# Hybrid pooling / gated-MLP encoder on eight cores: the conv branch's mean and variance taken with the data as the stationary side, and the weight casts of later layers moved

**Profiler page.** The page is one execution under the profiler, slowest core; times in us unless marked ns, Lnnn a source line. Parts: engine busy times, 40 slices in busy tenths (PEclk is TensorE's granted clock), DMA queues, the critical chain, the costliest instruction groups (busy, mean ns, idle before and its releaser), DMA issues.

```text
span 4178.2 us, 69102 instructions; the slowest of 8 cores (4153.4 to 4178.2 us)
## 1 busy us (share of the span) xinstructions
PE 3951.4 (95%) x23704; PEld 2156.6 (52%) x23704; DVE 2348.8 (56%) x3502; ACT 1254.9 (30%) x2360; POOL 1096.1 (26%) x1581
## 2 busy tenths in 40 slices
PE   4899999999798998999999999999998999999998
PEld 2445455645454545555555454555555555555554
DVE  2475666687354361726275665658772727272726
ACT  2223232222141413323333232323223242323232
POOL 2242414032214141122222414131331313122202
PEclk9999999999999999999999999989999999999999
DMA  8958595557759678474849655644558665748462
GB/s 206 206 165 166 133 171 139 142 160 174 220 136 200 177 151 219 119 237 121 240 114 184 147 131 134 149 131 147 159 168 226 172 192 148 216 111 242 135 200 81
DMA packets 421898, 696.53 MB, mean 167 GB/s; under 512 B 212210, under 2 KB 306290, under 8 KB 380596
## 3 DMA queue, kind: packets, MB, share of 16 engines
q1 hardware_dynamic: 193748, 515.44, 39.7%
q0 software_dynamic: 135648, 159.59, 22.7%
q10 hardware_dynamic: 92160, 17.08, 2.3%
HBM read 647.16 MB, written 156.70 MB: 192 GB/s over the span
## 4 chain that ended last, share of the span: by engine, by line
PE 81%; DMA 8%; ACT 2%; DVE 2%; issue 2%; POOL 2%; ACTq 1%; SPq 1%; DVEq 0%; POOLq 0%
PE ps L716 51%; PE ps L757 20%; PE ps L772 5%; DMA U<-zd 3%; PE ps L900 3%; DMA zd<-concat 2%; ACTq L1075 1%; DMA xb<-xin 1%; PE ps L916 1%; ACT U L1089 1%; PE ps L880 1%; POOL rbuf L1463 1%; DMA rbuf<-w_out 1%; DVE U L1244 1%; PE ps L912 0%
## 5 line engine op out<-in xcount | busy, mean ns | idle before, releaser
L716 PE MATMUL ps<-xT,wbuf 128*128 128x384 bf16 (+4 forms) x14208 | 2542.3, 340 | 97.5 <-DVE xT L1161 40.6
L716 PEld LDWEIGHTS ps<-xT,wbuf 128*128 128x128 bf16 x14208 | 1380.9, 98 | 1204.8 <-issue 130.2
L757 PE MATMUL ps<-wout_bf,concat 128*128 128x512 bf16 (+1 forms) x4192 | 912.6, 380 | 9.6 <-DVE concat L1259 9.6
L757 PEld LDWEIGHTS ps<-wout_bf,concat 128*128 128x128 bf16 (+1 forms) x4192 | 410.7, 98 | 506.7 <-issue 16.7
L946 ACT ACTIVATE rbuf<-rbuf,mvt 128x1024 f32<-128x1024 f32 (+1 forms) x131 | 150.4, 1148 | 945.7 <-POOL mvt L1460 553.0
L1306 DVE SCALAR_TENSOR_TENSOR concat<-U,ps 128x384 bf16<-128x384 bf16 (+1 forms) x168 | 90.1, 566 | 525.7 <-ACT U L1041 426.4
L1463 POOL TENSOR_TENSOR rbuf<-rbuf,lnb 128x1024 f32<-128x1024 f32 (+1 forms) x131 | 308.6, 2356 | 202.4 <-ACT rbuf L946 189.9
L1399 POOL DMA_DIRECT2D xb<-xs_a x260 | 140.1, 547 | 577.4 <-DVE xT L1161 531.6
L1176 DVE SCALAR_TENSOR_TENSOR rbuf<-rbuf,ps 128x512 f32<-128x512 f32 x262 | 172.1, 675 | 189.4 <-PE ps L757 112.5
L900 PE MATMUL ps<-U 128*128 128x112 bf16 (+1 forms) x3200 | 176.9, 219 | 81.3 <-DMA U<-zd 71.1
L1198 DVE TENSOR_TENSOR U<-ps,U 128x384 bf16<-128x384 f32 (+3 forms) x160 | 94.1, 593 | 280.5 <-PE ps L716 248.7
(11 more groups left out here) (92 smaller groups left out, 3031.2 us busy)
## 6 DMA issues: line engine op xcount, KB each, us to landing
wbuf<-wu_s SPq DMA_DIRECT2D x232, 1024.0 KB, 6.2
U<-wc_s SPq DMA_DIRECT2D x80, 1280.0 KB, 9.6
xs_a<-rbuf POOLq DMA_DIRECT2D x260, 128.0 KB, 2.4
rbuf<-xs_a SPq DMA_DIRECT2D x520, 64.0 KB, 4.6
wu_s<-w_o POOLq DMA_DIRECT2D x96, 256.0 KB, 10.6
wc_s<-U SPq DMA_DIRECT2D x64, 320.0 KB, 3.8
rbuf<-xin SPq DMA_DIRECT2D x33, 512.0 KB, 7.6
xb<-xs_a POOLq DMA_DIRECT2D x260, 64.0 KB, 5.9
```

The costliest lines, as they stand in the source:

```text
L716: i = e.matmul(bank(b)[:, 0:n], lhsT=wbuf[:, slot, kc, c0:c0 + 128], rhs=a, start=kc == 0, stop=kc == 7)
L757: i = e.matmul(bank(b)[0:n, 0:512], lhsT=concat[:, kq, c0:c0 + n], rhs=wout[:, kq, h * 512:(h + 1) * 512], start=kq == first, stop=kq == last)
```

**Old kernel.**

| | before |
|---|---|
| time, median of 3 runs | 4183.2 us |
| profiled execution: its time, its span | 4179.83 us, 4178.2 us |
| TensorE matmul busy | 3951.4 us (95%) |
| VectorE busy | 2348.8 us (56%) |
| ScalarE busy | 1254.9 us (30%) |
| GpSimd busy | 1096.1 us (26%) |
| chain that ended last | PE 81%, DMA 8%, ACT 2%, DVE 2%, issue 2%, POOL 2% |
| granted TensorE clock, mean of a core | 0.977 to 0.980 of full |

**Reference program.**

```python
def sgu_conformer_layer(x, ...):                      # odd layers
    u, v, gc, a, bglu, gd = split_cols(x @ w_in, [1024] * 6)
    v = layer_norm(v, sgu_ln_g, sgu_ln_b)             # branch C
    ...                                               # ws = masked sgu_w, per block of 128 positions
    yc = u * sv * jax.nn.silu(gc)
    z = a * jax.nn.sigmoid(bglu)                      # branch D
    z = causal_depthwise_conv(z, dconv_w, dconv_b)    # 31 taps
    z = jax.nn.silu(layer_norm(z, dnorm_g, dnorm_b))  # mean, variance over 1024 channels
    yd = z * jax.nn.silu(gd)
    return jnp.concatenate([yc, yd], axis=-1) @ w_out
```

**Modification.** The sums are taken with the data as the stationary side: for each 128 positions, eight weight loads of the data and eight products with one column of ones, for the values and for their squares. The mean and variance then lie with positions on the partitions, as a few columns. VectorE makes the mean and variance + eps, GpSimd the power -0.5, and SyncE writes both to DRAM (`statd`) and loads them back spread over all 128 partitions; ScalarE's square root and VectorE's reciprocal over the full rows are gone. The sums move behind the first tile of the second `g` unit, and the steps are spread otherwise over the `c` units. The casts of the list `bg` no longer ride on the output tiles of odd stages but, one for each half unit, in the `c` units; the `a` units of even stages have none, so the `b` units have more; the casts of `urgent` no longer lie in the `d` units. The mask of the spatial weights is made two units ahead of its product. In the very first stage, GpSimd casts units 1 and 2 instead of ScalarE.

```diff
@@ -283,6 +283,8 @@
             if s == 3 and q == 1:
                 self.add("oload", l // 2)
             if s == 3 and q == 4:
+                self.add("omask", l // 2)
+            if s == 3 and q == 6:
                 self.add("oset", l // 2)
             if s == 0 and l > 0 and q == 2:
                 self.add("lnload", l)
@@ -306,7 +308,6 @@
             j = self.next_unit()
             self.add("a", k, g, j)
             self.load_unit(j + 3)
-            self.tick()
 
     def wc(self, k, q):
         i = SEQ[k][0] // 2
@@ -343,7 +344,6 @@
                 if q >= 2:
                     self.cv(k, q - 2)
                 self.add("zR", k, q)
-            self.ticks(self.urgent, 2)
             if s == 0 and u == 1:
                 self.add("lnload", l)
         j0, j1 = self.next_unit(), self.next_unit()
@@ -359,7 +359,7 @@
         self.add("vend", k, j0, j1)
         self.load_unit(j0 + 3)
         self.load_unit(j1 + 3)
-        self.ticks(self.urgent, 2)
+        self.ticks(self.urgent, 3)
         j = self.next_unit()
         for c in range(4):
             self.add("g", k, 0, c, j)
@@ -367,25 +367,30 @@
                 self.add("sqr", k, 2 * c + 2)
                 self.add("sqr", k, 2 * c + 3)
         self.load_unit(j + 3)
-        self.ticks(self.urgent, 2)
-        self.add("stat", k)
-        self.add("fin1", k)
-        self.add("fin2", k)
+        self.ticks(self.urgent, 3)
         j = self.next_unit()
         for c in range(4):
             self.add("g", k, 1, c, j)
             if c == 0:
+                self.add("stat", k)
+                self.add("fin1", k)
+                self.add("fin2", k)
+            if c == 2:
                 self.add("fin3", k)
-            if c >= 2:
-                self.add("step", k, c - 2)
+            if c == 3:
+                self.add("step", k, 0)
         self.load_unit(j + 3)
+        self.ticks(self.urgent, 4)
         self.preload(k)
         for u in range(4):
             j = self.next_unit()
             for qq in range(2):
-                self.add("step", k, 2 * u + qq + 2)
+                n = 2 * u + qq
+                for c in ((1,), (2,), (3,), (4,), (5,), (6,), (7, 8), (9,))[n]:
+                    self.add("step", k, c)
                 self.c(k, u, qq, j)
-            self.ticks(self.urgent, 2)
+                self.ticks(self.bg, 1)
+            self.ticks(self.urgent, (3, 3, 0, 0)[u])
 
     def t_one(self, k, idx):
         self.add("T", k, idx)
@@ -397,8 +402,6 @@
         if idx + RB - 1 < len(subs):
             self.rload(kp, idx + RB - 1)
         self.add("o", kp, idx)
-        if SEQ[kp][0] % 2 == 1:
-            self.ticks(self.bg, 2)
 
     def build(self):
         for idx in range(4):
@@ -446,7 +449,7 @@
             if (l, s) == (2, 0):
                 self.bg += self.lcast(3) + self.taps(1)
             self.quota = -(-len(self.bg) // (5 - s))
-            self.pace = max(1, -(-self.quota // 12))
+            self.pace = max(1, -(-self.quota // 8))
             if l % 2 == 0:
                 self.even(k)
             else:
...
@@ -733,7 +741,7 @@
         def unit_ready(k, j, whole=True):
             l, _ = SEQ[k]
             if j < 8:
-                by = ac if j < 3 else po
+                by = ac if j == 0 else po
                 pe.wait_ge(by, by.at("wcp", j, 3))
             else:
                 pe.wait_ge(w_in[j % 3], w_in[j % 3].at("w", j))
@@ -903,18 +911,16 @@
             elif what == "stat":
                 _, k = ev
                 _, Wo, _, _ = odd_dims(*SEQ[k])
-                H = Wo // 2
-                for h in range(2):
-                    b1 = take(ac, "mean", k, h)
-                    b2 = take(dv, "var", k, h)
+                b = take(dv, "var", k)
+                for c in range(Wo // 128):
                     for q in range(8):
                         pe.wait_ge(cz_in[q % 2], cz_in[q % 2].at("cz", k, q))
-                        i = e.matmul(bank(b1)[:, 0:H], lhsT=onesB, rhs=concat[:, 8 + q, h * H:(h + 1) * H], start=q == 0, stop=q == 7)
-                    i.then_inc(mm.sem, mm.up("mean", k, h))
-                    pe.wait_ge(ac, ac.at("sq", k, 7))
+                        i = e.matmul(bank(b)[:, c:c + 1], lhsT=concat[:, 8 + q, c * 128:(c + 1) * 128], rhs=onesB[:, 0:1], start=q == 0, stop=q == 7)
+                pe.wait_ge(ac, ac.at("sq", k, 7))
+                for c in range(Wo // 128):
                     for q in range(8):
-                        i = e.matmul(bank(b2)[:, 0:H], lhsT=onesB, rhs=sqb[q][:, h * H:(h + 1) * H], start=q == 0, stop=q == 7)
-                    i.then_inc(mm.sem, mm.up("var", k, h))
+                        i = e.matmul(bank(b)[:, 8 + c:9 + c], lhsT=sqb[q][:, c * 128:(c + 1) * 128], rhs=onesB[:, 0:1], start=q == 0, stop=q == 7)
+                i.then_inc(mm.sem, mm.up("var", k))
 
     def scalar(e):
         act = Eng(e)
...
@@ -1087,22 +1093,6 @@
                 if q >= 5:
                     act.wait_ge(mm, mm.at("cv", k, 7))
                 e.activation(out=sqb[q][:, 0:Wo], in_=concat[:, 8 + q, 0:Wo], func=AF.Square, bias=dbc[:, q:q + 1]).then_inc(ac.sem, ac.up("sq", k, q))
-            elif what == "fin1":
-                k = ev[1]
-                _, Wo, _, _ = odd_dims(*SEQ[k])
-                H = Wo // 2
-                act.wait_ge(mm, mm.at("var", k, 1))
-                for h in range(2):
-                    sl = slice(h * H, (h + 1) * H)
-                    b = bank(banks["mean", k, h])[:, 0:H]
-                    e.activation(out=dd[0][:, sl], in_=b, func=AF.Square, scale=1.0 / 1024.0).then_inc(ac.sem, ac.up("m2", k, h))
-                    e.activation(out=ssum[:, sl], in_=b, func=AF.Copy, scale=1.0 / 1024.0).then_inc(ac.sem, ac.up("mean", k, h))
-            elif what == "fin2":
-                k = ev[1]
-                _, Wo, _, _ = odd_dims(*SEQ[k])
-                act.wait_ge(dv, dv.at("var", k, 1))
-                act.wait_ge(po, po.at("ones"))
-                e.activation(out=ssq[:, 0:Wo], in_=ssq[:, 0:Wo], func=AF.Sqrt, bias=smalls[:, 1:2]).then_inc(ac.sem, ac.up("sd", k))
             elif what == "step":
                 _, k, c = ev
                 i_ = SEQ[k][0] // 2
@@ -1277,7 +1267,7 @@
                     t = wcl[:, (n * PER + g) * LAGS * PH:(n * PER + g + 1) * LAGS * PH].rearrange("p (d f) -> p d f", d=LAGS)
                     e.tensor_tensor(out=w, in0=rep[:].unsqueeze(1).unsqueeze(3).to_broadcast([128, LAGS, GC, PH]),
                                     in1=t.unsqueeze(2).to_broadcast([128, LAGS, GC, PH]), op=ALU.mult).then_inc(dv.sem, dv.up("band", i_, n))
-            elif what == "oset":
+            elif what == "omask":
                 i_ = ev[1]
                 for n in (0, 3):
                     dve.wait_ge(set_in[n], set_in[n].at("set", i_))
@@ -1286,6 +1276,8 @@
                     e.tensor_tensor(out=a, in0=a, in1=maskT, op=ALU.mult).then_inc(dv.sem, dv.up())
                 dve.wait_ge(dv, dv.n)
                 e.tensor_copy(out=wsT[:].rearrange("p h n -> p (h n)"), in_=wsf).then_inc(dv.sem, dv.up("mask", i_))
+            elif what == "oset":
+                i_ = ev[1]
                 dve.wait_ge(mm, mm.at("dbm", i_))
                 e.tensor_scalar(out=dbm[:], in0=bank(banks["dbm", i_])[:, 0:1], scalar1=-1.0 / 1024.0, scalar2=None, op0=ALU.mult).then_inc(dv.sem, dv.up("dbm", i_))
                 dve.wait_ge(dv, dv.n)
@@ -1335,24 +1327,23 @@
                     dv.mark("blockend", k)
             elif what == "fin1":
                 k = ev[1]
-                _, Wo, _, _ = odd_dims(*SEQ[k])
-                H = Wo // 2
-                for h in range(2):
-                    sl = slice(h * H, (h + 1) * H)
-                    dve.wait_ge(mm, mm.at("var", k, 1))
-                    dve.wait_ge(ac, ac.at("m2", k, h))
-                    e.scalar_tensor_tensor(out=ssq[:, sl], in0=bank(banks["var", k, h])[:, 0:H], scalar=1.0 / 1024.0, in1=dd[0][:, sl], op0=ALU.mult, op1=ALU.subtract).then_inc(dv.sem, dv.up("var", k, h))
-            elif what == "fin3":
-                k = ev[1]
-                _, Wo, _, _ = odd_dims(*SEQ[k])
-                dve.wait_ge(ac, ac.at("sd", k))
-                e.reciprocal(out=ssq[:, 0:Wo], in_=ssq[:, 0:Wo]).then_inc(dv.sem, dv.up("rstd", k))
+                nch = odd_dims(*SEQ[k])[1] // 128
+                p = bank(banks["var", k])
+                dve.wait_ge(mm, mm.at("var", k))
+                dve.wait_ge(st_out, st_out.n)
+                e.tensor_scalar(out=toks[:, 0, 0:nch], in0=p[:, 0:nch], scalar1=1.0 / 1024.0, scalar2=None, op0=ALU.mult).then_inc(dv.sem, dv.up("mean", k))
+                e.tensor_scalar(out=toks[:, 1, 0:nch], in0=p[:, 8:8 + nch], scalar1=1.0 / 1024.0, scalar2=EPS, op0=ALU.mult, op1=ALU.add).then_inc(dv.sem, dv.up("var", k))
+                dve.wait_ge(dv, dv.n)
+                e.tensor_tensor(out=toks[:, 2, 0:nch], in0=toks[:, 0, 0:nch], in1=toks[:, 0, 0:nch], op=ALU.mult).then_inc(dv.sem, dv.up())
```

(34 more changed lines are left out.)

**Predicted.** It took TensorE to bound the kernel, with its idle time what counts. From 4183 us it took 12 (squares), 38 and 12 (casts) and 8 (mask), added 15 (trip): 4128, predicted as 4130 us, range 4090 to 4180.

**Outcome.** The edit cost 3.5% of the run time.

The changed kernel is slower: the ratio to the kernel before is 1.0353, with a 95% interval of 1.0299 to 1.0408. The runs that are compared took 4324.26 and 4334.2 us, against 4169.73 to 4193.56 us before. In other runs a whole die ran at a lower clock (up to 4783.2 us), before and after alike, and they are not compared.

A forecast was written before the change was run, and what follows sets the result against it.

The forecast's parts named there:

- The bound: Whole kernel: TensorE bounds it, busy 3951.4 of 4178.2 us; little to gain on its work, its idle time counts.
- The trip, taken as 1.5 us a stage, 15 us in all: First step waits for two DRAM transfers instead of the 5.75 us reciprocal; VectorE has little slack: 15 us lost.
- The way to the other side: Transfers 8 us late each stage, products at 80 ns, casts stalling c units' weights: about 4210 us; chance of slower 0.07.
- The casts, 38 + 12 us: Layer 1 casts off output tiles: about 38 us with lost clock; both layers' first stages, output-weight casts: 12 us together.
- the mask, 8 us: Spatial-weight mask moved ahead of its product: 8 us gained.
- The wait for the squares, 12 us: TensorE's 12.3 us wait for the squares should mostly go, as the sums come one g tile later.
- The one-column products, counted as nothing: Statistics sums: 1040 products at 56 ns take 56 to 60 us, against 56 us before, so no gain counted.

**Why the prediction was wrong.**

The cause of the slowdown is the trip of mean and reciprocal deviation through DRAM. With the trip left out, and the sums, the steps' order and the casts all as in the change, the kernel took 4069 to 4095 us; with it, 4324 and 4334 us. The same trip with the positions reordered, so that a write goes out in 128 pieces of up to 28 bytes in place of up to 896 of 4 bytes, took 4122 to 4142 us. So most of the cost hangs on the small pieces.

- **The bound.** The prediction held TensorE to be the bound, with its idle time as what counts. That was right: its busy time changed from 3951.4 to 3932.9 us, and the new 145 us of the profiled span are idle time, with a lower granted clock (0.958 against 0.977).
- **The trip, taken as 1.5 us a stage, 15 us in all.** This is the step that failed, by its size. The mechanism was named: the first step waits for two transfers in place of the reciprocal, and VectorE has little slack in the c units. But the writes go out as single 4-byte elements, up to 1792 packets in a stage, which land after 9.4 to 28.3 us, and the load back takes another 4.8 to 10.1 us in the chain of the slowest core. The first step began 40.6 us after the sums in the third stage of layer 1, against 10.6 us before. TensorE's new waits on the slowest core are 202.6 us. With 203 in place of 15 the prediction's own sum is 4183 - 70 + 203 = 4316 us, against 4324 and 4334 measured. That closeness is in part luck: without the trip the kernel lay about 100 us below the one before, and not 70, and the trip cost about 240 us, and not 203. The waits counted here are those of the c units alone; the rest of the 240 us was not split up.
- **The way to the other side** put the transfers 8 us late in each stage, and reached 4210 us only with slower products and casts that stop the c units. Those two did not come: the products took 25 ns each, and with the casts moved alone no c unit stopped TensorE. The transfers alone were enough, since the first step came up to 30 us later than before.
- **What was not seen: the collision.** GpSimd works in order, so its power, which waits for the sums, holds back the loads of the next stage's x until the very moment of the writes. On the slowest core that is so in seven of the ten stages, where the writes took 18.1 to 28.3 us; in the three others they took 11.0 to 12.9 us. With these loads moved ahead of the sums the kernel took 4227 to 4252 us, some 90 us less. On the slowest core the writes then took 10.5 to 11.6 us in eight of ten stages, and 22.4 and 15.6 us in the other two. The collision costs this much only with the small pieces: the reordered ones landed in 1.4 to 4.3 us on the slowest core, beside x loads issued in the same moment. The Trainium skill, "DMA: Bandwidth & Descriptors", section "Queues, rings and completion order", states that a DMA engine takes turns between the queues it has work for, and drains a whole packet (some 9 to 17 descriptors) of one before it switches. That agrees with 1824 small transfers of one queue, 4.0% of the engines' time, stretched over 28 us while the other queue filled 72.6%; the order of the turns itself is not shown by the trace.
- **The casts, 38 + 12 us, and the mask, 8 us.** The mechanism was right, and so was the 38 us for the second and third stage of layer 1. With these changes alone the kernel took 4108.32 and 4110.96 us, ratio 0.9814 (0.9733 to 0.9896), so about 70 us against the 58 forecast. The wait for the rows read back fell from 71.1 to 29.1 us, the second and third stages of layer 1 from 194 and 193 to 176 and 175 us, and the clock in them rose from 0.95 and 0.96 to 0.99. The 12 + 8 us were too small: layer 1 reached its first sums 19 us earlier, and the way from layer 1's last sums to layer 3's first was 19 us shorter. These two stretches also hold the other moves of casts, which were not measured apart.
- **The wait for the squares, 12 us.** In the changed kernel it is gone from TensorE's waits; with the casts moved alone it was still 12.8 us.
- **The one-column products, counted as nothing.** Estimated at 56 ns each from 128-column products behind fresh weights, they took 25 ns (56 in 1.38 and 1.42 us). A stage's sums fell from about 6 to 2.8 us, some 30 us in ten stages. The kernel without the trip was 13 to 42 us faster than that with the casts alone; this fits, but that pair also differs in the squares' wait and in the steps, so the products' gain on the time was not isolated.

The spread of the cores comes with the 4-byte writes: spans of 4181.9 to 4322.7 us, where they lay within 25 us before and within 49 and 19 us with the trip left out and with the longer pieces. Why some cores suffer more was not settled. The fastest core issued its x loads beside the writes too, yet its writes took 10 to 19 us; its c units stop TensorE for 122 us in all.

**What to carry to other kernels.**

Before a small result is sent through DRAM to change its layout, count the packets that its access pattern makes and not its bytes: 3.5 KB in 896 pieces of 4 bytes is slow, and reordering the positions so that a partition's values are neighbours made it 128 pieces and took the stops in the c units from 202.6 to 10.3 us. When an engine that works in order gets a new operation with a late input, look at what stands behind it in its queue: here the loads of the next stage were held until they met the writes. A latency is priced from its issue to the first use on the engine that has no slack, and from a row of the same kind of transfer; where no row has such small pieces, the range must be wider. Here the trip was priced at 1.5 us a stage, and a single write took 9.4 us at the least.

**What the hardware showed that was not expected.**

- One-column products behind a fresh 128-column weight load went at 25 ns each. With every seventh position as the weight's column the same 56 products took 2.99 us, 53 ns each; the median weight load took 152 in place of 96 ns. First the changed kernel, then that with the positions reordered:

```profile
L918 PEld LDWEIGHTS ps<-onesF,concat x520: 95/96/98, 1170.6 to 4194.3; 128*128 128x128 bf16 x174
...
L918 PEld LDWEIGHTS ps<-onesF,concat x520: 124/152/154, 1168.3 to 4006.9; 128*128 128x128 bf16 x174
```

The kernel with 28-byte pieces therefore gives about 3 us a stage back in the products, some 30 us over ten stages by this estimate. That would be most of the 27 to 72 us by which it lies above the kernel without the trip.

- A transfer of 3.5 KB took from 1.4 to 28.3 us to land, by its pieces and by what another queue did at the time, with the engines moving 22 GB/s in a stretch where it took 28 us. Between cores with the same loads beside it, it still differed (28.1 and 14.2 us in the third stage of layer 1).
